# The low halves of the own and memory weight blocks, all made by VectorE

## What was changed

All 56 low halves are made by DVE. Blocks 0 to 3 are made by DVE at the start of the own stage (block 0 was made by POOL in the first block before), and `low(g)` makes both blocks of group g + 2. SP and PE wait for DVE's count alone. One wait is added: in the groups behind the last gated one DVE waits for POOL's last product of line 912 before it adds, since these groups write where POOL reads.

```diff
         def by_pool(k):
-            return k % 2 == 0
+            return False
...
                 nc.gpsimd.tensor_tensor(hParts[:, :, OWN:2 * OWN], hOwn, hParts[:, :, 0:OWN].bitcast(F32), ALU.subtract)
-                own_low(pool, nc.gpsimd, 0)
...
             @block.gpsimd
             def _(pool):
-                own_low(pool, nc.gpsimd, 2)
                 for g in range(1, len(GROUPS)):
-                    if g + 2 < len(GROUPS):
-                        own_low(pool, nc.gpsimd, blocks_of(g + 2)[0])
...
                 def summed(g):
                     dve.wait_ge(s_used, blocks_of(g)[-1] + 1)
+                    if g > SILU[-1]:
+                        dve.wait_ge(s_gp, len(SILU))
...
                 def low(g):
 
-                    if g + 2 < len(GROUPS):
-                        own_low(dve, nc.vector, blocks_of(g + 2)[1])
+                    for k in blocks_of(g + 2) if g + 2 < len(GROUPS) else ():
+                        own_low(dve, nc.vector, k)
...
-                own_low(dve, nc.vector, 1)
-                own_low(dve, nc.vector, 3)
+                for k in range(4):
+                    own_low(dve, nc.vector, k)
```

## The computation

```python
h = rmsnorm(x, g_norm)
z = jnp.einsum('btd,de->bte', h, w_in)
(cq, ckv_raw, kr, z_a, f_raw, qb_raw, i_raw, z_b, qc_raw, z_c, g_raw) = jnp.split(z, ...)
...
o_a = attend(q_nope, q_pe, ckv, k_pe)            # latent attention
o_b, s_new = hgrn2_recurrence(silu(qb_raw), 1 - f, log(f), i_raw, s0)
o_c = cross_attn(qc_raw, mem_k, mem_v)           # 256 memory tokens, mem_k/v = rmsnorm(mem) @ w_mem_kv
o = jnp.stack([o_a * silu(z_a), o_b * silu(z_b), o_c * silu(z_c)], axis=2)
proj = jnp.einsum('btne,ned->btnd', o, w_branch)
y = jnp.einsum('btd,de->bte', jnp.sum(gate * proj, axis=2), w_out)
```

## The kernel as it stood

| | us |
|---|---|
| median of 3 runs | 573.27 (571.08 to 573.96) |
| profiled execution: span of the slowest core, core 1 | 572.4 |
| spans of the eight cores in it | 552.8 to 572.4 |
| PE busy on core 1 | 504.7 (88%) |
| DVE busy on core 1 | 313.1 (55%) |
| ACT busy on core 1 | 209.0 (37%) |
| POOL busy on core 1 | 177.0 (31%), of it 70.4 in 28 low halves |

### Profiler output for the unedited kernel

The page is one execution under the profiler, slowest core; times in us unless marked ns, Lnnn a source line. Parts: engine busy times, 40 slices in busy tenths (PEclk is TensorE's granted clock), DMA queues, the critical chain, the costliest instruction groups (busy, mean ns, idle before and its releaser), DMA issues. The chain is left out here.

```text
span 572.4 us, 8598 instructions; the slowest of 8 cores (552.8 to 572.4 us)
## 1 busy us (share of the span) xinstructions
PE 504.7 (88%) x3633; PEld 448.7 (78%) x3633; DVE 313.1 (55%) x373; ACT 209.0 (37%) x311; POOL 177.0 (31%) x107
## 2 busy tenths in 40 slices
PE   4879999999999997869988899998997299999965
PEld 2658899999999997758878798898973267768964
DVE  3895100455344345699999967388705165332733
ACT  4843030211111114476662435375434042321442
POOL 0660042322000003583678734252007300000830
PEclk9987999999999998988997979998999599999978
DMA  8840023202210000797565545466308900900601
GB/s 208 281 138 6 1 74 110 75 11 100 74 74 0 1 1 0 227 261 234 172 220 170 200 143 194 143 219 163 115 0 248 333 9 1 330 2 13 248 0 41
DMA packets 23768, 69.32 MB, mean 121 GB/s; under 512 B 3153, under 2 KB 5489, under 8 KB 23601
## 3 DMA queue, kind: packets, MB, share of 16 engines
q1 hardware_dynamic: 22034, 63.53, 34.7%
q0 software_dynamic: 1408, 4.72, 2.6%
q10 hardware_dynamic: 288, 0.52, 0.2%
HBM read 65.42 MB, written 2.29 MB: 118 GB/s over the span
## 5 line engine op out<-in xcount | busy, mean ns | idle before, releaser
L236 POOL TENSOR_TENSOR own_weights_low<-sb,own_weights_high 128x1024 bf16<-128x1024 f32 x28 | 70.4, 2514 | 63.2 <-ACT own_weights_high L232 55.1
L232 ACT CAST own_weights_high<-sb 128x1024 fp32r<-128x1024 f32 x56 | 57.3, 1045 | 45.3 <-PE ps L1059 36.2
L1052 PE MATMUL ps<-own_h_parts,own_weights_high 128*128 128x272 f32 x384 | 64.1, 312 | 6.2 <-DVE sb L920 4.0
L1052 PEld LDWEIGHTS ps<-own_h_parts,own_weights_high 128*128 128x128 f32 x384 | 54.4, 202 | 7.8 <-DVE sb L920 4.7
L236 DVE TENSOR_TENSOR own_weights_low<-sb,own_weights_high 128x1024 bf16<-128x1024 f32 x28 | 51.0, 1825 | 15.7 <-ACT own_weights_high L232 8.5
L541 PE MATMUL ps<-h_high,weights_high 128*128 128x344 f32 x264 | 44.0, 322 | 0.6 <-DVE sb L457 0.6
L541 PE MATMUL ps<-h_low,weights_high 128*128 128x344 f32 x264 | 43.5, 320 | 0.0
L541 PEld LDWEIGHTS ps<-h_high,weights_high 128*128 128x128 f32 x264 | 41.7, 188 | 0.9 <-DVE sb L457 0.8
L541 PEld LDWEIGHTS ps<-h_low,weights_high 128*128 128x128 f32 x264 | 42.0, 188 | 0.0
L379 ACT ACTIVATE sb<-sb 128x1032 f32<-128x1032 f32 x8 | 8.5, 1066 | 88.4 <-DVE sb L457 88.4
L484 POOL TENSOR_TENSOR weights_low<-raw_weights,weights_high 128x1024 fp32r<-128x1024 f32 x10 | 28.2, 2834 | 37.7 <-ACT weights_high L326 37.7
(11 more groups left out here) (317 smaller groups left out, 1028.3 us busy)
## 6 DMA issues: line engine op xcount, KB each, us to landing
sb<-w_own SPq DMA_DIRECT2D x48, 512.0 KB, 4.6
raw_weights<-w_all SPq DMA_DIRECT2D x14, 512.0 KB, 4.0
sb<-w_branch SPq DMA_DIRECT2D x24, 256.0 KB, 5.5
sb<-w_mem SPq DMA_DIRECT2D x8, 512.0 KB, 6.7
sb<-w_out SPq DMA_DIRECT2D x8, 512.0 KB, 7.0
tokens<-x_t SPq DMA_DIRECT2D x7, 516.0 KB, 11.3
raw_weights<-w_own SPq DMA_DIRECT2D x3, 512.0 KB, 3.6
sb<-w_uq SPq DMA_DIRECT2D x3, 512.0 KB, 6.7
```

The costliest lines, as they stand in the source:

```text
L232: nc.scalar.copy(ownHigh[k % PARTS], ring[k % RING]).then_inc(s_ohi, 1)
L236: engine.tensor_tensor(ownLow[k % PARTS], ring[k % RING], ownHigh[k % PARTS].bitcast(F32), ALU.subtract)\
L1052: nc.tensor.matmul(out, ownHigh[k % PARTS][:, c, :], hParts[:, c, :], start=c == 0, stop=False, skip_group_check=True)
```

## A guess before measuring

DVE, partly standing still behind POOL's low halves, was taken to bound 247 to 331 us, PE from 336.6. 3.8 - 1.0 + 3.2 + 2.3 - 0.5 = 7.8 us off 573.3 gives 565.5; 8 in 10: 557 to 572.5.

## Measured

Change in run time: -1.2%.

| | before | after |
|---|---|---|
| median of the runs, us | 572.43 (571.08 to 573.96, 4 runs) | 566.03 (563.38 to 568.45, 4 runs) |
| ratio | | 0.988, 95% interval 0.983 to 0.993 |
| span of the profiled execution, us | 572.4 (core 1) | 561.5 (core 1) |
| own stage, start of the first product to start of the last reduction, mean of the cores, us | 162.96 | 159.44 |
| its start behind the start of line 463 (head 7), us | 10.36, on core 2 8.70 | 6.54 on every core |

The change makes the kernel faster by 1.2% by the ratio, 6.4 us between the medians; 565.5 us was predicted. In a slow run the cores of one die stand at a lower clock than the others and take some per cent longer, so ratios compare fast runs alone. The profiled execution after is the fastest of its four, which is why the spans lie 11 us apart and the medians only 6.4.

A forecast was written before the change was run, and what follows sets the result against it.

The forecast's parts named there:

- Step 1: End of the first block: line 463 short again, PE idles less and keeps full clock; 3.8 us gained, all cores.
- Step 2: Start of the own stage: block 5's load waits for DVE's low half 0; 1.0 us lost, bounds -1.2 and +0.5.
- Step 3: 247 to 331 us, DVE-bound: 19.2 us of relief less 16.0 for 14 added low halves; 3.2 us gained.
- rival B: Relief is spent again at lines 912 and 909, or PE drops to 1.2 GHz; 571 us, chance 0.15.
- Step 4: Behind level 4: PE's wait for line 1002 and clock loss in level 5's products go; 2.3 us gained.
- Step 5: Tail from 336.6 us: added low halves hide behind PE's matmuls, except before DVE's very last work; 0.5 us lost.
- A: Core 1's late wait in attention moves: it shrinks, 555 us (chance 0.12), or grows, 570 to 575 us (0.07).
- rival C: DVE stands still behind each added low half as long as it ran, 2.3 us each; 581 us, chance 0.08.

The follow-up runs named there:

- the ten memsets: The changed kernel with ten extra GpSimd memsets of 128x2048 elements that nothing waits for, one with each of groups 9 to 18; 562.84 us.
- all together: The changed kernel with POOL's three products late, DVE's first four low halves earlier, the last groups' even low halves on POOL; 561.05 us, ratio 0.977.

## Looking back

### The prediction against the runs

The time and the main mechanism held, the mechanism by experiment. Two terms were mis-sized, in opposite directions, and nearly cancelled. Core 1 is the prediction's core; the mean of the cores is beside it.

| step | predicted | core 1 | mean |
|---|---|---|---|
| 1 end of the first block | 3.8 | 3.8 | 3.6 |
| 2 start of the own stage | -1.0 | +1.0 | +0.6 |
| 3 to level 4 | 3.2 | 0.9 | 1.5 |
| 4 behind level 4 | 2.3 | 2.6 | 1.6 |
| 5 tail | -0.5 | -0.5 | -0.2 |
| sum | 7.8 | 7.8 | 7.1 |

(Core 1 between single instructions: the low half of group 5 17.72 and then 16.74 us from the stage's start; from it to level 5's products 81.19 and 80.30; to the transposes behind level 7 18.35 and 15.72; to the last reduction 45.46 and 45.95. The means between the same instructions: 18.20 and 17.60, 81.54 and 80.04, 17.33 and 15.72, 45.89 and 46.07.)

That core 1's sum is 7.8 to the tenth is luck: in the second trace of the changed kernel the same sum on its core 1 is 6.6. Core 1's span fell by 10.9 us; of the rest 0.9 lies ahead of line 463 and 2.3 behind the stage, and no step speaks of either.

**Step 1 held** on core 1, part by part: line 463 at 0.22 us, idle 1.30, full clock. The run with block 0 alone moved shows it by itself, 3.82 us on seven cores. "All cores have it" did not hold: core 2 had kept 2.4 GHz behind the same idle time before, and gained 2.16 us.

**Step 2 has the wrong sign**, and on core 1 lies outside its bounds (-1.2 to +0.5). Its size is not well known: in single cores the 3rd reduction varies by 6 us from start to start, and over the nine traces with this start the mean is 0.1 to 1.0 us ahead of the one trace before. The cost was there in part: the ring's first load goes out 1.25 us after the stage begins, and the kernel whose loads wait for nothing is 0.8 to 1.7 us ahead at the 3rd reduction. What I under-counted is what goes with POOL's low halves: in the kernel before PE waited 1.12 and 0.34 us for them and 0.61 for a low half of DVE's. "PE's waits for POOL's low halves there go" stood in the text without a number.

**Step 3 is mis-sized: 0.9 on core 1, 1.5 on the mean, instead of 3.2.** (The stretch above that is 1.9 us shorter takes in 1.0 of level 5's products.) What DVE did on core 1 from the 3rd reduction to level 5's products, each instruction counted from the end of the one before it where their records overlap:

| us of DVE | counted | measured |
|---|---|---|
| low halves | +9.6 (14 added: 16.0; relief 6.4) | +13.5 (13 added) |
| all other work | -12.8 | -15.6 |
| idle | 0 | +1.2 |
| sum | -3.2 | -0.9 |

The low halves are the term that failed. In the stretch above 27 took 37.2 us instead of 27 x 1.14 = 30.8; some 5.5 of the 6.4 are still standing still (a free pair is recorded with 2.35 us, not 2.28), where I had left 1.2 for POOL's remaining work. 2.2 each came from the two pairs beside lines 899 and 905. I took POOL's remaining products as they stood before; but with its low halves gone POOL's queue was empty, the rotary product ran 25 us sooner, and at level 0 DVE now had two low halves ahead of the rotary sum instead of one, the second held for 3.4 us by POOL's product: from DVE's last latent scale to the reduction it took 7.8 us instead of 4.4. Taking the products away from there gave 4.3 and 1.7 us. That was rival B's mechanism, at part of its size. The other forms gave back more than I counted, above all line 996 (2.75 us before, 1.28 after), which I had left out, and the three full updates of line 1000 (2.7 us instead of 1.5). Where the step gained is not where I said either: on the mean of the cores 0.5 us from the 3rd to the 10th reduction, 3.3 lost at level 0 (10th to 11th), 2.0 gained in levels 1 to 3 (11th to 15th), where I expected some to be given back, and 2.5 gained at level 4 (to the 16th).

**Step 4: the wait held on every core, the clock did not.** Before, the stretch took 18.3 us on cores 1, 3 and 5, and 16.7 on the other five; after, it takes 15.7 on all. So it gave 2.6 us on three cores and 1.0 on five. I had read the loss of the clock from core 1, one of the three.

**Step 5 held.** On cores 0, 1, 2, 5 and 7 the tail takes 45.5 us before and 45.95 after; on the other three it took 46.3 to 46.8 before, which hides it in the mean. With the tail back on POOL six of the eight cores are at 45.4 to 45.6 again.

**The range.** The bounds of the steps add up to between -1.3 and 13.6 us gained, not 0 and 12.4 as the sum has it.

**Rivals.** A: the late wait was 13.6 us on core 1 after 15.1, 12.1 on core 3 after 12.0, so it neither grew nor shrank by much; core 1's rest behind its stage took 177.6 us after 179.9. C: refuted, since a free pair of low halves takes 2.35 us and the next instruction begins behind it. The Trainium skill ("VectorE: DVE Perf Modes", The DRAIN you can't avoid) puts a drain of about the duration less 266 ns after each operation; the 2.1 us per low half that came of reading it as time behind the operation are refuted with rival C.

**What would show it.** The stage began at 225.1 and ended at 383.8 on core 1 (near 226 and 384 said). DVE is 96% busy in the stretch. Wrong: the low halves' mean is 1.31 us, not 1.2, and PE's 2.9 us wait went at one place and one of the same length came at another.

### What to carry to other kernels

Before work is shared between GpSimd and VectorE, look for short VectorE instructions that take the length of the GpSimd instruction beside them and end with it: here each difference on GpSimd cost the stage 1.1 to 1.2 us even when it carried no work at all, and a memset none. When such work is taken off GpSimd, follow what is left in its queue: it runs earlier, and may meet VectorE where that sets the pace. Put it where TensorE is the bound; here 5.7 us of it cost nothing there. And price a clock loss from all cores, not from one: of eight with the same wait, three lost 1.6 us more than the others.

### What was not expected of the hardware

- The exclusion works the other way too. POOL's gate on 272 columns (line 908 after) took 1.06 us at 239.97 on core 1. In the levels, with the ten memsets, one took 3.84: DVE had begun a pair of low halves at 313.42 and followed it without a gap by three updates, up to its mask copies at 317.17, and the gate ended at 317.87. So it stood through several DVE instructions, not only the one it met:

```profile
314.03 3.84 POOL L915 TENSOR_TENSOR sb<-sb 128x272 f32<-128x272 f32 x1 [0.58 <-ACT sb L818]
```

- Two cores of a die may have a lower granted clock for much of an execution and the other two of that die not. In the profiled execution of all together core 2 was at 0.81 in nearly every stretch from 400 us on, core 0 of the same die at 1.00 up to 500; their spans are 559.4 and 535.6 us. What brings it on is open. The same 20 us in both:

```profile
440.00:460.00 20.00, 19.38 (x152) 13.91 (x149) 10.13 (x19) 6.33 (x13) 0.63 (x1) 0.81 0.34 121
```

```profile
440.00:460.00 20.00, 17.99 (x187) 15.45 (x188) 7.71 (x15) 6.58 (x13) 0.00 (x0) 1.00 0.46 156
```

- DVE's late wait before that one line (7.7 to 15.9 us, where neither loads nor gathers were moved) stood on cores 1 and 3 in the first traces and on 5 and 7 in those of the experiments, always two cores of one die.
- The same idle time of PE does not bring the same clock: after 3.46 to 3.49 us of idle before line 551 seven cores had a granted clock of 0.59 to 0.61 over lines 551 and 565, for the most part at 1.2 GHz, and core 2 one of 1.00, at 2.4 GHz.
